# Two projected tiles of 32 and 24 columns as float32 products on four column groups

### What is the reference?

```python
# the mixer of the second layer; h is [512, 1024]
z, xbc, dt = split(h @ m_w_in)            # 2048, 4096 and 32 columns
dt = softplus(dt + m_dt_bias)             # one step size for each head and token
...
# the attention block; h is [512, 1024]
proj = h @ w_in                           # qa ka va qb kc vc ks vs kw vw g_nsa g_a g_b
gates = sigmoid(g_nsa)                    # 24 columns
y_b = gates[..., 0] * o_cmp + gates[..., 1] * o_slc + gates[..., 2] * o_win
```

### What was edited?

The padded zeros are left out of the arithmetic. A new function `few_columns` takes 32 columns of the raw float32 chunk as the stationary operand and multiplies them with `h_hi` and `h_lo`, both as plain float32: 8 slices of K times 2 parts, 16 products of 512 columns. Slice k = 2j + k0 goes to column group j, whose result lands on PSUM partitions 32j to 32j+31, so that four groups each hold a partial sum over two slices. `fold`, four 32 x 32 identities under each other, replaces the identity in the turning, which becomes a float32 product and adds the four partial sums on its way. The PSUM bank is now copied out on all 128 partitions, and the sigmoid of the gates moves behind the turning. In `four`, the narrow tile leaves the turns over slices and is computed after slice 5 of the other three, when all of the input is there. The product reads `raw`, so the load that overwrites this buffer waits for `chunk_done` instead of `lo_ready`; in the loop of `w_in` this holds for every chunk of that buffer.

```diff
...
 TA = 256
 BUCKETS = 32
+
+FEW = 32
 CHUNKS = dict(a_in=24, a_out=8, f_in0=44, f_out0=32, m_in=1 + GROUPS * GSTEP, m_out=16,
               f_in1=44, f_out1=32, w_in=33 + 8, up=8, w_out=8, g_in=44, g_out=32)
...
         m_lo = view(G + 44 * KB, "m_lo", [P, 16, S], F32R)
         y_m = view(G, "y_m", [P, KD, S])
         sums_m = view(G + 16 * KB, "sums_m", [P, 3, S])
-        dts = view(G + 24 * KB, "dts", [HEADS, S])
+        dts = view(G + 24 * KB, "dts", [P, S])
         dtt = view(G + 26 * KB, "dtt", [P, 6, NT, HEADS])
         cs = view(G + 76 * KB, "cs", [HEADS, PACK])
...
         root = sb("root", [P, 5, NT])
         ssum = sb("ssum", [P, NT])
         unit = sb("unit", [P, 3])
+        fold = sb("fold", [P, FEW])
         last_w = sb("last_w", [P, 4, 2])
         banks = ctx.enter_context(nc.psum_tensor("bank", [P, 8, S], F32))
...
         @block.sync
         def _(sp):
-            def load(src, c, it=0, n=0, cols=CH * P):
+            def load(src, c, it=0, n=0, cols=CH * P, freed=lo_ready):
                 s = c % RING
                 if c >= RING:
-                    sp.wait_ge(lo_ready, c - RING + 1 + it * n)
+                    sp.wait_ge(freed, c - RING + 1 + it * n)
                 dst = raw[:, s].rearrange("p k m -> p (k m)")[:, 0:cols]
                 sp.dma_start(dst, src).then_inc(raw_in[s], 16)
...
                 dst = io["rows"][hh, 0:P * (w + 1)].rearrange("(p w) -> p w", p=P)[:, 0:w]
                 sp.dma_start(dst, io["brow"][hh:hh + 1, n0:n0 + w].broadcast_to([P, w])).then_inc(rows_wr, 16)
-            def uniform(name):
+            def uniform(name, few=None):
                 n = CHUNKS[name]
                 with sp.Fori(0, n // RING) as it:
                     for u in range(RING):
-                        load(at(io[name], it * RING + u), C0[name] + u, it, RING)
+                        load(at(io[name], it * RING + u), C0[name] + u, it, RING, freed=chunk_done if u == few else lo_ready)
                 for u in range(n - n % RING, n):
                     load(io[name][u], C0[name] + u)
...
             def mixer_weights(first, last):
                 for i in range(first, last):
-                    load(io["m"][i], C0["m_in"] + i)
+                    load(io["m"][i], C0["m_in"] + i, freed=chunk_done if i == RING else lo_ready)
             def decay_rows(g, f):
...
             mixer_weights(GSTEP * GROUPS + 14, CHUNKS["m_in"] + CHUNKS["m_out"])
             uniform("f_in1")
             pairs("f_out1")
-            uniform("w_in")
+            uniform("w_in", w_chunk(QKV["gn"]) % RING)
             uniform("up")
             uniform("w_out")
             uniform("g_in")
...
                 b = bank_of(T0[name] + u, it, n)
                 chunk(C0[name] + (u if c is None else c), it, n, b, CH, 0, xs, True, True, I0[name] if wait else None)
-            def four(name, n):
+            def few_columns(c, bank):
+
+                pe.wait_ge(lo_ready, c + 1)
+                for k0 in range(2):
+                    for i, h in enumerate((h_hi, h_lo)):
+                        for j in range(P // FEW):
+                            k = 2 * j + k0
+                            rows = slice(FEW * j, FEW * (j + 1))
+                            mm = nc.tensor.matmul(psum[bank][rows, :], raw[:, c % RING, k, 0:FEW], h[:, k, :].bitcast(F32),
+                                                  start=k0 == 0 and i == 0, stop=k0 == 1 and i == 1, skip_group_check=True)
+                mm.then_inc(chunk_done, 1)
+
+            def four(name, n, few=False):
                 tiles = [bank_of(T0[name] + i) for i in range(4)]
...
                         lower(i, k)
                 for k in range(KD - 2):
-                    turn(k, range(4))
-                for i in range(4):
+                    turn(k, range(few, 4))
+                if few:
+                    pe.wait_ge(hi_out, KD * (n + 1))
+                    pe.wait_ge(in_ready, I0[name] + KD)
+                    few_columns(C0[name], tiles[0])
+                for i in range(few, 4):
                     for k in (KD - 2, KD - 1):
                         turn(k, (i,))
...
             ffn(0)
-            four("m_in", 2)
+            four("m_in", 2, True)
             def ssd_sum(g):
                 pe.wait_ge(gacc, g + 1)
...
             b = T0["m_in"] % 4
             pe.wait_ge(bank_free[b], T0["m_in"] // 4 + 1)
             for i in range(NT):
-                mm = nc.tensor.transpose(psum[4][:, i * HEADS:(i + 1) * HEADS], dts[:, i * P:(i + 1) * P], ident[0:HEADS, 0:HEADS])
+                mm = nc.tensor.matmul(psum[4][:, i * HEADS:(i + 1) * HEADS], dts[:, i * P:(i + 1) * P], fold[:], start=True, stop=True)
             mm.then_inc(dt_turn, 1)
             def step_sums():
...
                 mm.then_inc(cmp_sum, 1)
             for u in range(4, GATE0):
-                single("w_in", u, wait=False, c=w_chunk(u))
+                if u == QKV["gn"]:
+                    few_columns(C0["w_in"] + w_chunk(u), bank_of(T0["w_in"] + u))
+                else:
+                    single("w_in", u, wait=False, c=w_chunk(u))
                 if u in CMP_AFTER:
                     compress(CMP_AFTER.index(u))
                 if u in range(4, 8):
...
                     pe.wait_ge(bank_free[t % 4], t // 4 + 1)
                     if i >= 2:
                         pe.wait_ge(v_out, i - 1)
-                    rows = P if i < 3 else 24
                     for q in range(NT):
-                        mm = nc.tensor.transpose(psum[6 + i % 2][:, q * P:q * P + rows], stage(i)[0:rows, q * P:(q + 1) * P],
-                                                 ident[0:rows, 0:rows])
+                        if i < 3:
+                            mm = nc.tensor.transpose(psum[6 + i % 2][:, q * P:(q + 1) * P], stage(i)[:, q * P:(q + 1) * P], ident)
+                        else:
+                            mm = nc.tensor.matmul(psum[6 + i % 2][:, q * P:q * P + FEW], stage(i)[:, q * P:(q + 1) * P], fold[:],
+                                                  start=True, stop=True)
                     mm.then_inc(vt_done, 1)
                 if u == 12:
                     fold_parts(0)
...
                 if u in QK_TILE:
                     nc.scalar.activation(qk[:, QK_TILE[u], :], psum[b][:], ACT.Copy).then_inc(bank_free[b], 1)
                 elif u == QKV["gn"]:
-                    nc.scalar.activation(stage(3)[0:24, :], psum[b][0:24, :], ACT.Sigmoid).then_inc(bank_free[b], 1)
+                    nc.scalar.activation(stage(3), psum[b][:], ACT.Copy).then_inc(bank_free[b], 1)
                 elif u < GATE0:
                     nc.scalar.activation(stage(u - QKV["va"]), psum[b][:], ACT.Copy).then_inc(bank_free[b], 1)
                 if u == 1:
...
                     if i < 3:
                         nc.scalar.activation(vab[:, i], by_token, ACT.Copy).then_inc(v_out, 1)
                     else:
-                        nc.scalar.activation(gates[:], by_token[:, :, 0:24], ACT.Copy).then_inc(v_out, 1)
+                        nc.scalar.activation(gates[:], by_token[:, :, 0:24], ACT.Sigmoid).then_inc(v_out, 1)
                 if u in (5, 10):
                     kv = u // 10
...
                     dve.wait_ge(grp_ready, 4 * G + s - 1)
                 taps(tb[:, s % 2, :], psum[t % 4][:], "m_conv", 4 * G + s, 4, bank_free[t % 4])
+            dve.wait_ge(kst_in, 16)
+            nc.vector.tensor_reduce(fold[:], ident.rearrange("p (j m) -> p m j", j=P // FEW), AX.X, ALU.add)
             done(C0["m_in"])
-            dve.wait_ge(kst_in, 16)
             dve.wait_ge(dtp_in, 16)
             b = T0["m_in"] % 4
-            nc.vector.tensor_copy(dts[:], psum[b][0:HEADS, :]).then_inc(bank_free[b], 1)
+            nc.vector.tensor_copy(dts[:], psum[b][:]).then_inc(bank_free[b], 1)
             by_head = lambda t: t.rearrange("p (i h) -> p i h", i=NT)
             SUM_P, EXP_P, SER_P, MAX_P = (by_head(psum[5][:, i * P:(i + 1) * P]) for i in range(4))
             X, SUM, SERIES, DENOM, DT, DTA = (dtt[:, i] for i in range(6))
```

### What did one profiled run look like?

The page is one execution under the profiler, slowest core; times in us unless marked ns, Lnnn a source line. Parts: engine busy times, 40 slices in busy tenths (PEclk is TensorE's granted clock), DMA queues, the critical chain, the costliest instruction groups (busy, mean ns, idle before and its releaser), DMA issues.

```text
span 2135.8 us, 28457 instructions
## 1 busy us (share of the span) xinstructions
PE 2104.0 (99%) x10280; PEld 1724.0 (81%) x10280; DVE 1154.7 (54%) x1804; ACT 973.9 (46%) x1337; POOL 973.3 (46%) x421
## 2 busy tenths in 40 slices
PE   9999999999999999999999999999999999999998
PEld 6788888888888888878888888888777788888886
DVE  7876666312477788877422221420677655666422
ACT  6325634334444555544544343453556553444432
POOL 4444544456543433335544456565221244444563
PEclk9999999999999999999999999999999999999999
DMA  8763566833333433413233223344321132333232
GB/s 349 263 220 127 198 231 248 221 94 97 103 126 115 146 114 106 146 58 111 89 98 98 86 79 99 100 146 146 104 63 41 54 105 88 93 102 94 81 99 73
DMA packets 74480, 267.48 MB, mean 125 GB/s; under 512 B 8648, under 2 KB 11592, under 8 KB 67994
## 3 DMA queue, kind: packets, MB, share of 16 engines
q1 hardware_dynamic: 71018, 260.43, 38.4%
q10 hardware_dynamic: 3376, 5.90, 0.9%
HBM read 262.95 MB, written 8.07 MB: 127 GB/s over the span
## 4 chain that ended last, share of the span: by engine, by line
PE 77%; issue 13%; POOL 5%; DVE 3%; DMA 1%; ACT 0%; SPq 0%; POOLq 0%; DVEq 0%; ACTq 0%
PE bank L588 64%; POOL wlo L537 5%; PE bank L1042 3%; PE bank L1114 2%; PE bank L611 1%; PE bank L1099 1%; PE bank L1063 1%; PE bank L1082 1%; DMA ada_first<-ada_d 1%; PE bank L615 1%; DVE x L1748 1%; DVE ada_first L1775 1%; PE bank L983 1%; PE bank L732 1%; DVE sq L1744 0%
## 5 line engine op out<-in xcount | busy, mean ns | idle before, releaser
L537 POOL TENSOR_TENSOR wlo<-raw,whi 128x1024 fp32r<-128x1024 f32 x382 | 928.1, 2438 | 1093.9 <-ACT whi L1184 1093.8
L1184 ACT ACTIVATE whi<-raw 128x1024 fp32r<-128x1024 f32 x382 | 400.8, 1055 | 551.4 <-PE bank L588 541.8
L588 PE MATMUL bank<-h_hi,whi 128*128 128x512 f32 x1632 | 639.3, 392 | 0.1
L588 PE MATMUL bank<-h_lo,whi 128*128 128x512 f32 x1632 | 635.3, 389 | 0.0
L588 PE MATMUL bank<-h_hi,wlo 128*128 128x512 f32 x1632 | 635.2, 389 | 0.0
L588 PEld LDWEIGHTS bank<-h_hi,whi 128*128 128x128 f32 x1632 | 306.3, 188 | 67.3 <-issue 3.4
L588 PEld LDWEIGHTS bank<-h_hi,wlo 128*128 128x128 f32 x1632 | 306.3, 188 | 63.8
L588 PEld LDWEIGHTS bank<-h_lo,whi 128*128 128x128 f32 x1632 | 306.4, 188 | 62.7
L588 PE MATMUL bank<-g_hi,whi 128*128 128x512 f32 x592 | 230.3, 389 | 0.0
L588 PE MATMUL bank<-g_lo,whi 128*128 128x512 f32 x592 | 230.3, 389 | 0.0
L588 PE MATMUL bank<-g_hi,wlo 128*128 128x512 f32 x592 | 230.3, 389 | 0.0
(11 more groups left out here) (366 smaller groups left out, 2800.6 us busy)
## 6 DMA issues: line engine op xcount, KB each, us to landing
raw<-f_in_d SPq DMA_DIRECT2D x88, 512.0 KB, 3.6
raw<-m_d SPq DMA_DIRECT2D x65, 512.0 KB, 3.7
ada_f<-ada_d SPq DMA_DIRECT2D x24, 1024.0 KB, 6.8
raw<-g_in_d SPq DMA_DIRECT2D x44, 512.0 KB, 3.6
raw<-w_in_d SPq DMA_DIRECT2D x41, 512.0 KB, 3.7
ada_a<-ada_d SPq DMA_DIRECT2D x16, 1024.0 KB, 5.0
csb<-cs_d SPq DMA_DIRECT2D x32, 448.0 KB, 6.2
raw<-a_in_d SPq DMA_DIRECT2D x24, 512.0 KB, 5.9
```

The source lines that it names most:

```text
L537: nc.gpsimd.tensor_tensor(wlo[:, s], raw[:, s], whi[:, s].bitcast(F32), ALU.subtract).then_inc(lo_ready, 1)
L588: mm = nc.tensor.matmul(psum[bank][:], w[:, s, kk, :], xs[part == "lo"][:, k, :], start=first and kk == 0 and i == 0, stop=last and kk == ...
L1184: nc.scalar.activation(whi[:, s], raw[:, s], ACT.Copy).then_inc(hi_ready, 1)
```

### What were the times without the change?

| | |
|---|---|
| time, median of 3 runs | 2137.43 us |
| the profiled execution, its own time | 2137.88 us |
| its span in the profile | 2135.8 us |
| TensorE (PE) busy | 2104.0 us, 99% |
| VectorE (DVE), ScalarE (ACT), GpSimd (POOL) busy | 1154.7, 973.9, 973.3 us |
| mean granted TensorE clock | 0.996 |
| chain that ended last | PE 77%, issue 13%, POOL 5%, DVE 3% |

### What was predicted before the run?

TensorE was taken to bound the kernel wherever the change acts. A 6.1 us loss in the mixer less 1.4 us saved in the late projection gave +4.7 us, 2142.1 us, range 2138.0 to 2149.0.

### Did it help?

Change in run time: +0.51%.

The kernel after the change takes 2148.15 us (median of 5 runs, 2147.89 to 2149.7), the kernel before 2137.43 us (2135.13 to 2138.98) beside it: 10.7 us more, a ratio of 1.0051 with a 95% interval of 1.004 to 1.0061. The profiled execution's span is 2146.2 us against 2135.8.

What follows compares the result with a forecast made beforehand.

Steps and rivals of the forecast that it cites:

- 6.1 us lost in the mixer: Mixer start: the fifth tile starts near 605.0 instead of 598.93, a loss of 6.1 us that hides the turning.
- 1.4 us saved in the late projection: Late projection: the tile, among ready work, saves 1.84 us; the float32 turnings cost about 0.4 us more.
- A narrow tile costs about 3.6 us instead of 5.44.: Both narrow tiles: 24 products (5.44 us) become 16 float32 products in four rounds of 0.86, about 3.6 us with entry.
- One after another: Both narrow tiles: if column groups ran in sequence, each tile takes 13.8 us, time near 2162 us; one chance in ten.
- In the mixer the tile must wait for the last low part of the input.: Mixer's first four tiles: TensorE catches up with the producers and waits until 593.74; the tail ends about 601.5, against 598.5.
- the 3 us that were forecast: Mixer, strongest way to not slower: fifth chunk ready when the tail tiles end, only 3 us lost, 2139.0 us.
- The fifth chunk is late, since its load waits for the product.: Mixer: load waits for the product (near 597.4), lands in 3.7 us, splits about 3.6 more; tile starts near 605.0.
- Every product runs at full speed.: Whole sum: products counted 0.227 us apart and float32 rounds at 0.86 us, with no term for a lower clock.
- In the late projection the held load has three chunks in front of it and costs nothing.: Late projection: three chunks, about 12 us, stand in front of the held load, so it costs nothing.

### Why was the prediction right about the mixer and wrong about the late projection?

The forecast was 2142.1 us, 4.7 us more than before: 6.1 us lost in the mixer and 1.4 us saved in the late projection. Measured were 2148.15 us, 10.7 us more. The direction and the mechanism in the mixer were right, the late projection came out with the other sign, and the loss is more than twice what was forecast. That the total still fell inside the range of 2138.0 to 2149.0, 0.85 us from its upper end, is luck: the forecast names no cost that reaches up there.

The main cause of the outcome is shown: the float32 products read the raw weights, so loads that overwrite this buffer were made to wait until TensorE is done. With the narrow tiles reading the rounded weights, which hold no load back, the kernel took 2139.92 us: 8.2 of the 10.7 us are gone with the same products. That counts the stretches of low clock behind the waits as part of the holds' cost.

- **A narrow tile costs about 3.6 us instead of 5.44.** Right. Four float32 products of 512 columns on four column groups took 0.86 us, as long as one of full width, and four such rounds 3.4 us. One after another, 16 products would take 13.8 us, so the gain is 4.0 times. The Trainium skill ("TensorE: Matmul & The Clock Gate", Part 3, Measured speedup vs the span model) gives 2.38 times for three column tiles; this trace shows the whole factor for four, more than that ratio would suggest, and the measurement decides.
- **In the mixer the tile must wait for the last low part of the input.** Right: TensorE stood 2.7 us there. The last low part ended at 593.35 us and the tile began at 593.46. Without held loads the stretch to the sixth mixer tile is 3.5 us longer than before the change: the 3 us that were forecast, and about 0.5 us of turning. TensorE was not short of work time here but had too little work ready: with three tiles instead of four in each turn it overtook the engines that produce the input.
- **The fifth chunk is late, since its load waits for the product.** Right: its tile began at 604.44, forecast 605.0, in a stage that had begun 0.4 us sooner. TensorE stood 2.2 us.
- **Every product runs at full speed.** The sum had no term for a lower clock, and this missed. After the waits in the mixer, eight products ran 0.43 us apart instead of 0.227, and that tile took 1.6 us longer; after the 3.3 us wait in the late projection the narrow tile took 5.3 us instead of 3.4. With small products filling the waits, which ended within 0.3 us of where they had, the clock stayed at 1.00 in both places, and the two stretches were 4.0 us shorter together. The kernel as a whole gained 2.2 us by it, and its interval overlaps the full change's.
- **In the late projection the held load has three chunks in front of it and costs nothing.** This is the step that failed. It is true of chunk 9, which overwrites the narrow one: with only that load held the kernel took 2143.0 us, 0.9 from the forecast, and the late projection saved about what was forecast (1.8 us of tile less 0.5 us of turning). But the loop holds every chunk of that buffer, and chunk 5 should come in before the first four tiles run. Its load was issued 31 us ahead of its use before the change and 3.7 us after. It waited until TensorE was done with chunk 1, one of the first four tiles; ScalarE stood 3.57 us for the data, and all behind it on ScalarE's queue came late: eight DMA issues, the next rounding, and the copy of a tile that TensorE was about to turn. TensorE stood 3.3 us, not for the late chunk but for the copy behind it. The unneeded hold cost 5.1 us, clock included.

The sums close within about 1 us. The unneeded hold costs 5.1 us; the kernel with only the needed holds and the one with none differ by 3.1 us (2143.0 against 2139.92), which is mainly the mixer's hold; 2.4 us stay. By the stretches of the profiles (from the first product of the mixer to its sixth tile, and in the late projection from the end of the first four tiles to the seventh) the mixer's hold is worth 4.0 us, but without holds the late projection is 0.75 us longer (it keeps a wait of 0.5 us). Of the 4.0 us, 2.2 are the wait and the rest is the clock, and that rest may not belong to the hold: in two other kernels with the same mixer, the one with only the needed loads held and the one with the mixer's tile alone, the low stretch came already behind the wait for the input, at the same total. What stays is by the stretches 3.5 us lost in the mixer, less 1.0 us of tile plus 0.5 us of turning in the late projection, 3.0 us against the 2.4 us measured. How much of the mixer's 3.5 us another order would win back was not tried.

### What carries over to other kernels?

A buffer that a second reader holds longer costs what stands behind its reload, in the order of every queue on the way: follow the held load through the queues of the DMA issuer and of the engine that waits for the data, to the next result that the bottleneck needs. Where a hold is written into a loop, list every chunk that it touches and not only the one that needs it, above all at the start of a phase, whose first chunks are loaded ahead while the phase before still runs: a hold there takes that lead away (here 31 us became 3.7). Less work on the busiest engine helps only where work is ready: in a stage that is fed slice by slice, the engine catches up with its producers and stands.

### What did the runs show of the hardware?

- Four column groups of 32 worked fully side by side on float32 products of 512 columns: 0.86 us for four, 0.86 us for one of full width (668.76 to 669.62 us in the kernel before). Going from them to full-width products took one start-to-start distance of about 1.0 us (596.03 to 597.03) instead of 0.86; the products behind are also fp32r and no longer float32, and no run separates the two.
- A wait of TensorE of 2 to 3 us can be followed by 1.2 GHz for a while, but not always, and the place moves between kernels with the same code there. With no load held the mixer's 2.7 us wait was followed by no slow products in the profiled execution. With only the needed loads held, and with the mixer's tile alone, it was: from 594 to 599 us the rounds of four products took up to 1.71 us instead of 0.86 (granted clock 0.83 from 590 to 600 us). In the full change it was not, and the slow products came behind the next wait, of 2.2 us. Near 941 us, where the change did nothing, a wait of 2.5 us (at 948 us after the change) was followed by slow products in the kernel before, in the one with filled waits and in the one with the mixer's tile alone, and not in the other three. The kernel before, then after:

```profile
940.88 2.08 PE L811 MATMUL bank<-sq,ones 128*128 128x512 f32 x2 [2.55 <-DVE sq L1975]
941.96 1.42 PE L893 MATMUL bank<-m_hi,whi 128*128 128x512 f32 x1
943.17 0.63 PE L893 MATMUL bank<-m_lo,whi 128*128 128x512 f32 x1
```

```profile
947.96 1.13 PE L830 MATMUL bank<-sq,ones 128*128 128x512 f32 x2 [2.54 <-DVE sq L2000]
948.52 0.79 PE L912 MATMUL bank<-m_hi,whi 128*128 128x512 f32 x1
949.15 0.40 PE L912 MATMUL bank<-m_lo,whi 128*128 128x512 f32 x1
```

Such a stretch is worth 1.5 to 2 us. That is no less than the late tile saved, and it sets how well small changes of this kernel can be told apart in one profile. The Trainium skill ("TensorE: Matmul & The Clock Gate", Why this matters for your kernels) asks to leave no longer idle gaps between bursts of matmuls, since the clock is halved after them. The run with filled waits agrees, with a granted clock of 1.00 where it had been 0.83; that the same wait is followed by the lower clock in one kernel and not in another is what these traces add.
